# Interleaving the first two output tiles of both output projections

**Trace summary.** How to read it: one execution, slowest core, us unless ns; L and a number is a source line. 1 busy time by engine, 2 the same in 40 slices (tenths; PEclk the granted TensorE clock), 3 DMA queues, 4 the chain that set the end, 5 groups by cost and what they waited for, 6 DMA issues and landing times.

```text
span 3622.6 us, 42028 instructions
## 1 busy us (share of the span) xinstructions
PE 3435.7 (95%) x15619; PEld 2782.0 (77%) x15619; DVE 918.7 (25%) x1517; ACT 1087.4 (30%) x1600; POOL 1387.1 (38%) x603
## 2 busy tenths in 40 slices
PE   6899898999997799989999999999999999999998
PEld 5877777778786577768887788777888888788786
DVE  4275433111214632220021221221111123200213
ACT  5344232332323433332222222222222222222322
POOL 3644232333342243334443333323444444444442
PEclk9999999999999899999999999999999999999998
DMA  5623221322341232223332222222333333333432
GB/s 192 186 59 88 59 70 53 80 77 79 112 116 59 86 94 79 78 70 94 98 93 73 80 80 81 81 70 81 99 93 98 93 104 93 93 93 98 125 102 71
DMA packets 603999, 328.93 MB, mean 91 GB/s; under 512 B 16616, under 2 KB 592368, under 8 KB 602880
## 3 DMA queue, kind: packets, MB, share of 16 engines
q1 hardware_dynamic: 595824, 317.57, 31.3%
q10 hardware_dynamic: 8080, 10.03, 0.9%
HBM read 314.71 MB, written 12.85 MB: 90 GB/s over the span
## 4 chain that ended last, share of the span: by engine, by line
issue 62%; POOL 24%; PE 11%; DVE 2%; ACT 1%; POOLq 1%; ACTq 0%; DVEq 0%
POOL w_lo L581 24%; PE proj L601 9%; PE s L738 0%; DVE xy L2488 0%; DVE xy L2487 0%; DVE m_h L2062 0%; POOLq L578 0%; POOLq L580 0%; PE t L639 0%; PE s L784 0%; DVE m_c L1993 0%; DVE r_b L2022 0%; PE s L787 0%; PE s L786 0%; PE s L639 0%
## 5 line engine op out<-in xcount | busy, mean ns | idle before, releaser
L581 POOL TENSOR_TENSOR w_lo<-raw,w_hi 128x1024 fp32r<-128x1024 f32 x572 | 1384.3, 2435 | 2184.4 <-ACT w_hi L1143 2164.3
L601 PE MATMUL proj<-ht_hi,w_hi 128*128 128x512 f32 (+1 forms) x4000 | 1560.3, 390 | 19.7 <-POOL w_lo L581 12.7
L601 PE MATMUL proj<-ht_hi,w_lo 128*128 128x512 f32 (+1 forms) x4000 | 1536.5, 384 | 0.0
L601 PE MATMUL proj<-ht_lo,w_hi 128*128 128x512 f32 (+1 forms) x4000 | 1536.1, 384 | 0.0
L601 PEld LDWEIGHTS proj<-ht_hi,w_hi 128*128 128x128 f32 x4000 | 756.7, 189 | 182.2 <-issue 37.1
L601 PEld LDWEIGHTS proj<-ht_lo,w_hi 128*128 128x128 f32 x4000 | 756.7, 189 | 151.4 <-issue 7.0
L601 PEld LDWEIGHTS proj<-ht_hi,w_lo 128*128 128x128 f32 x4000 | 755.7, 189 | 149.6
L1143 ACT ACTIVATE w_hi<-raw 128x1024 fp32r<-128x1024 f32 x570 | 583.4, 1053 | 771.5 <-PE proj L601 730.0
L601 PE MATMUL proj<-yh,w_hi 128*128 128x512 f32 x384 | 152.5, 397 | 4.4 <-DVE yl L2249 4.4
L601 PE MATMUL proj<-yh,w_lo 128*128 128x512 f32 x384 | 152.4, 397 | 0.0
L601 PE MATMUL proj<-yl,w_hi 128*128 128x512 f32 x384 | 152.1, 396 | 0.0
(11 more groups left out here) (476 smaller groups left out, 2381.4 us busy)
## 6 DMA issues: line engine op xcount, KB each, us to landing
raw<-in_w_in_dram SPq DMA_DIRECT2D x404, 512.0 KB, 3.7
raw<-in_w_out_dram SPq DMA_DIRECT2D x64, 512.0 KB, 4.0
raw<-in_xa_wkv_dram SPq DMA_DIRECT2D x16, 512.0 KB, 4.3
raw<-in_w_mem_kv_dram SPq DMA_DIRECT2D x16, 512.0 KB, 3.6
raw<-in_w_br_gla_dram SPq DMA_DIRECT2D x16, 512.0 KB, 3.9
raw<-in_w_br_pool_dram SPq DMA_DIRECT2D x16, 512.0 KB, 3.9
mem_tok<-in_mem_dram SPq DMA_DIRECT2D x4, 1024.0 KB, 7.8
x_tok<-in_x_dram SPq DMA_DIRECT2D x1, 4096.0 KB, 15.3
```

Of the source, the lines that this page charges most:

```text
L581: pool.tensor_tensor(w_lo[:, slot, :], raw[:, slot, :], w_hi[:, slot, :].bitcast(F32), ALU.subtract).then_inc(lo_done, 1)
L601: ins = pe.matmul(dst, w, x[:, kt, c0:c1], start=first and n == 0 and m == 0, stop=last and n == len(kts) - 1 and m == 2)
```

**Timings so far.**

| what | value |
|---|---|
| time, median of 3 runs | 3621.68 us (3620.66 to 3622.16) |
| the profiled execution's own time, and its span | 3624.34 us, 3622.6 us |
| TensorE matmul busy | 3435.7 us (95%), 15619 matmuls |
| granted TensorE clock, mean | 0.977 |
| GpSimd `w_lo` (L581), 572 of 128x1024 | mean 2435 ns |
| ScalarE `w_hi` (L1143), 570 of 128x1024 | mean 1053 ns |
| ScalarE square `n_sq` (L1181), one tile | mean 632 ns |
| VectorE `xy<-proj,n_x` (L2149), one tile | median 692 ns |
| ScalarE `xy<-proj` (L1732), one tile | median 600 ns |
| idle of TensorE at L601 put down to GpSimd's `w_lo` | 12.7 us in all |

**Reference program.**

```python
def first_block(x, ...):
    h = rms_norm(x, mix_norm_g[l])
    p = h @ w_in[l]
    ...
    y = jnp.concatenate([y_lru, y_ml, y_mo], axis=-1)
    x = x + y @ w_out[l]                 # "wout"
    hx = rms_norm(x, xa_norm_g[l])
    ...
def second_block(x, ...):
    ...
    merged = (gates[:, :, 0] * (y_a @ w_br_pool[l]) + ... )
    x = x + rms_norm_2(merged @ w_out[l], g_post[l])   # "wout2"
```

**Change tried.** In `wide`, which does both output projections, the first two calls of `unit` become one of `first_units`, a function the kernel already has. It waits for both PSUM banks, then goes once through the 16 contraction tiles and gives each tile three matmuls for the first output tile and three for the second, each into its own bank. It signals the first output tile's end (the second `half_done`) three matmuls before the second one's.

```diff
             def wide(name, fresh):
-                unit(H4[name], 0, Q2[name], 0, fresh=fresh)
-                unit(H4[name], 2, Q2[name], 1)
+                first_units(H4[name], Q2[name], 0, fresh)
                 with pe.Fori(1, KT // 2) as i:
                     unit(i + H4[name], 0, i + Q2[name], 0)
                     unit(i + H4[name], 2, i + Q2[name], 1)
```

**Predicted.** TensorE (95% busy) bounds the kernel, so idle time at a projection's start goes to the end. Late start, pause and low clock, 2 x (13.5 + 4.6 + 2.6) = 41 us, give 3662 us, range 3651 to 3672; slower 0.95.

**Outcome.** Slower: a run takes 1.2% more time than it did.

The changed kernel takes 3662.78 us (median of 4 runs, 3661.2 to 3664.04) against 3621.17 us for the kernel before on the same chip (4 runs, 3620.39 to 3622.16): 1.15% slower, ratio 1.0115 with a 95% interval of 1.0097 to 1.0132.

A forecast was written before the change was run, and what follows sets the result against it.

The forecast's parts named there:

- The late start: At each projection's start TensorE waits for the second output tile's low weights: 13.4 us lost at first, 13.6 at second.
- The pause behind both tiles: After both tiles end together, TensorE idles through evacuation, square, rounding and low part: about 4.6 us at each projection.
- The low clock after the pause: After each new idle, a stretch at a granted clock of 0.78, as after today's short idle: about 2.6 us lost.
- Nothing to win from the interleaving: At the starts at most 2.5 and 3.5 us to win; interleaving wins none, since the first activation tile comes no sooner.
- a way to end not slower: About 3616 us only if second tile's weights were split before the first activation tile, starting waits shrank, nothing else moved.

**Why the prediction was right.**

The main cause: the interleaved start needs the low weights of the second output tile before its first matmul, and these come late, because ScalarE rounds that tile's weights only after the 16 activation tiles. TensorE then stood 16.4 us at the first projection and 19.0 us at the second, where it had stood 2.5 and 3.5 us. With the two tiles one after the other, as before, but the start held for the same weights, the kernel took 3644.9 us, 23.6 us more than before. The second part, about 14 us, is a new pause behind the two tiles. The prediction added up these two and a stretch of slow clock behind the pause, 13.5, 4.6 and 2.6 us at each projection.

- *The late start, 13.4 + 13.6 us.* It was read from the time at which ScalarE begins the split (926.46 us) and GpSimd ends the first half (about 930.0), against TensorE's start at 916.33, less a short wait between the two tiles that falls away (0.3 and 1.5 us). The changed kernel started at 929.40 with everything before it 0.8 us earlier, so 13.9 us late, or 13.6 less that 0.3. With the start held alone, the traces show the two stages 13.3 and 12.5 us longer. The second is 1.1 us less than forecast, 0.8 of it because the stretch at the low clock behind that start was shorter (1.86 us lost against 2.67 before).
- *The pause behind both tiles, 4.6 us each.* Measured 5.08 and 4.42 us. It is a chain of four steps: the first tile is moved out of PSUM, it is squared, the next weights are rounded and their low part is made. This used to run behind the second tile and cannot when both tiles end within three matmuls of each other. With the second tile's weights split early and this chain left alone, the kernel still took 3634.5 us, 13.2 over before. With the chain cut instead, by splitting the next half while TensorE is at the two tiles, it took 3647.5 us, 15.3 less than the changed kernel.
- *The low clock after the pause, 2.6 us each.* By the spacing of the matmuls (0.427 us for a while instead of 0.227) 1.5 us were lost at the first projection and 2.9 at the second. Pause and clock together were forecast at 14.4 us and measured at 13.9.
- *Nothing to win from the interleaving.* With both splits moved early the interleaved kernel took 3622.7 us against 3621.3, ratio 1.0004 with an interval of 0.9994 to 1.0013. VectorE makes the 16 low activation tiles in 9.72 us, faster than one output tile's 48 matmuls use them, so a second stream of matmuls had no wait to fill. The prediction also named a way to end not slower, at 3616 us: the second tile's weights split before the first activation tile is ready, shorter starting waits, and nothing else moved. With those weights early and nothing else changed the kernel took 3634.5 us, and with the pause gone too it was level with the one before. The starting waits did not shrink but grew a little, to 3.1 and 4.6 us. They grew with VectorE's first low tile, which took 1.30 and 1.83 us instead of 0.69 while GpSimd was making the early low weights; the prediction had not seen that the two would meet.

The sum of 41 us was met by 41.6, which is closer than its parts are known. By the traces the late start came 1.2 us under its forecast, the pauses 0.3 over and the clock 0.8 under, 39.7 us in all; what the other 1.9 us are no run shows, and the 95% interval of the ratio is some 13 us wide. The mechanism was right; that the sum was met to 1 us is in part luck. The step that carried it was to ask of each wait that the new order has: which engine makes this, what stands before it in that engine's program, and when does it begin there now.

The Trainium skill, "TensorE: Matmul & The Clock Gate", section "Part 2: What happens when you issue a matmul", says that matmuls stay in program order and only weight loads are pulled ahead. The trace is in keeping with it: for 16.4 us no matmul of the first output tile ran, though its weights were there from the start and its activations came in the meantime. It is no test of it, as the wait for the second tile's weights stands in the program ahead of the first tile's matmuls too.

**What to carry to other kernels.**

Interleaving two accumulations joins their needs at the start and their ends at the finish: look up on the producers' engines when the second one's operands are made, and what was hidden behind the second one while the first was drained. By this case's reasoning it can pay only where fresh operands come more slowly than one accumulation uses them; no run here shows such a place. If it is wanted, the producers' order must change with it; here two moves on ScalarE gave back the loss to within 1.5 us (3622.7 against 3621.3 us). Work that is moved earlier meets other work there: look at what runs at that time on the engines that it wakes.

**What the runs showed of the hardware.**

A longer idle time did not cost more clock. The time that matmuls lost at the low level was 2.54 us after 2.5 us of waiting (kernel before, first projection), 2.51 after 16.4 and 1.65 after 19.0 (changed kernel, the two starts), 1.47 after 5.1 and 2.92 after 4.4 (its two pauses). Pauses of 0.4 and 0.7 us, with the next split moved early, and one of 1.6 us in the kernel before were followed by matmuls at the full rate. The two rates in the timeline of the changed kernel:

```profile
931.24 0.63 PE L625 MATMUL proj<-ht_lo,w_hi 128*128 128x512 f32 x1
931.67 0.63 PE L625 MATMUL proj<-ht_hi,w_lo 128*128 128x512 f32 x1
...
940.12 0.39 PE L625 MATMUL proj<-ht_hi,w_hi 128*128 128x512 f32 x1
940.34 0.39 PE L625 MATMUL proj<-ht_lo,w_hi 128*128 128x512 f32 x1
```

From start to start these are 0.43 us at the level of 1.2 GHz, and at that of 2.4 GHz 0.227 us on the average of the 37 spacings from 936.25 to 944.65 us. The Trainium skill, "TensorE: Matmul & The Clock Gate", section "Part 1: The HAM clock gate (the "warmup" mystery)", gives 426.7 and 215.7 ns from start to start of back-to-back matmuls of 512 columns at the two levels. The trace agrees on the first and shows some 11 ns more on the second.

VectorE and GpSimd were both slower where the early split made them run at once. At the second projection, with both edits of ScalarE's order, VectorE's first two low activation tiles took 1.83 and 2.87 us and GpSimd's two low halves 2.70 and 2.82 us. From the third tile on, with GpSimd done, VectorE took 0.68 us again, and GpSimd's two halves for the same tile took 2.34 and 2.36 us where they came late, with only the next split moved early. With only the second tile's weights split early, the same tiles took 1.83 and 2.87 us as well. At the first projection VectorE's first low tile took 1.30 us, and GpSimd's two halves were no slower (4.66 us together). That running at once is the reason is read from these times; no run tests it by itself.

The stretch between the two projections, in which no kernel differs from another, took 2310.2 us in the profile of the kernel before, 2307.5 in that of the changed one and 2306.8 to 2309.8 in those of the experiments. Nothing here shows why. Together with the 0.8 us in front of the first projection it is why the difference of the two spans (36.9 us) is less than the 40.3 us of the two stages; a single pair of profiles should not be trusted to better than some 3 us.
